# Moving key loads and value turns inside the compressing stage of a hybrid attention layer

## Chip, cores and metric

The kernel runs on one core of a Trainium2 chip. The metric is the device time of one execution in microseconds (us), lower is better. A trace of one execution, taken by the hardware profiler, tells what each engine did: PE (TensorE, matrix products), PEld (its weight loads), DVE (VectorE), ACT (ScalarE), POOL (GpSimd) and SP (SyncE, which only issues transfers and waits).

## The reference

One decoder layer on a sequence of 2048 tokens of width 1024, in float32. A combined projection feeds two token mixers: a recurrent one (RWKV-7) and a sparse attention with three branches. After them come a mixture of experts and a final gate. What matters here is the head of the sparse attention, cut from the reference:

```python
def compress(t, pos_emb, w1, w2):                 # t: 2048 tokens x 2 key heads x 64
    blocks = t[:, win] + pos_emb[None, None, :, None, :]          # 127 overlapping blocks of 32 tokens
    blocks = jnp.moveaxis(blocks, 3, 2).reshape(B, n_cmp, G, CMP_BLOCK * Dh)
    return jax.nn.gelu(blocks @ w1.astype(f32)) @ w2.astype(f32)

kcmp = compress(kc, cmp_pos_k.astype(f32), cmp_k_w1, cmp_k_w2)    # keys of the first branch
vcmp = compress(vc, cmp_pos_v.astype(f32), cmp_v_w1, cmp_v_w2)    # its values
...
gate = jax.nn.sigmoid((gate_logits + gate_b).astype(f32))
```

The second and third branch (selected blocks `ks, vs`, sliding window `kw, vw`) use their keys and values uncompressed.

## The kernel before

The program runs in stages, each a block that all engines enter and leave together: a front stage (projection and recurrent mixer, `fr_` tiles), the compressing stage (`cp_` tiles), the attention stage (`aq_` tiles), then mixing, experts and the final gate. The projection has written its columns, transposed, to a scratch `Z["z"]` in device memory, from which the compressing stage loads its inputs.

The compressing stage lies in `stage_nsa`, in the block of the `Stage` named "cp". It makes what the attention stage keeps in SBUF, in `at_` tiles: compressed keys and values (`kcmp`, `vcmp`), gates, and each full key and value split in a high and a low part, since one float32 product is made of several rounded ones. Tiles that bear on the change:

- `kv`: the input of the compression, 2 (a = 0 keys, a = 1 values) x 2 heads x 2048 per partition. Partitions 0 to 63 hold the tokens, 64 to 127 the same tokens shifted by half a block.
- `k_raw`: room for two of the four full keys (branch 0 is the window, branch 1 the selection, two heads each), 1 MiB per key, loaded as two halves of 64 partitions with the same data. `v_raw`: the full values of both branches.
- `acc`: PSUM of the first product of the compression; `tp`: four PSUM banks for values being turned (transposed); `out`: PSUM of the second product; `gp`: PSUM of the turned gates.

Each engine has an order of work written out by hand, and waits on semaphores:

- **SP** issues the loads: `kv` of the keys, `v_raw` twice, the first queries (`load_raw(sync, 0)`, `load_qf(sync, 0)`), keys 0 and 1, gate inputs, the second queries (`load_raw(sync, 1)`, which waits until POOL has split the first), then keys 2 and 3. The ACT queue issues `kv` of the values.
- **PE** makes the positional products, then two product runs of 32 steps, one for keys and one for values (L1618), then turns value banks 0 to 3 (L1604), makes the small second product (L1627, L1629), turns banks 4 to 7, and turns the gates (L1636).
- **ACT** applies Gelu to each run's result (L1659), makes the high part of eight value banks (L1663), the high part of keys 0 and 1 (L1645), the sigmoid of the gates (L1668), and the high part of keys 2 and 3.
- **DVE** follows ACT with the low parts of values (L1683) and of keys (L1678); between values 3 and 4 it copies `kcmp` and `vcmp` out of PSUM, and between keys 1 and 2 it adds the gate bias (L1693).
- **POOL** builds tables and splits the first two sets of queries (L1495, L1497).

Keys 2 and 3 are loaded where keys 0 and 1 were, so SP waits for DVE before it issues them:

```python
if i >= 2:
    sync.wait_ge(k_ok, i - 1)
```

Of the kernel before, what the change touches and what calls it, by code (L numbers as in the profile page):

```python
# [9 lines left out]
F32R = mybir.dt.float32r  # L10
I32 = mybir.dt.int32
ALU = mybir.AluOpType
# [4 lines left out]
P = 128  # L17
# [1424 lines left out]
def stage_nsa(nc, A, Z, shared, early):  # L1442
# [3 lines left out]
    with outer:  # L1446
# [53 lines left out]
        with ExitStack() as ctx:  # L1500
# [14 lines left out]
            out = st.ps("out", [P, 512])  # L1515
            tp = st.ps("tp", [P, 4, 512])
            gp = st.ps("gp", [P, NT * N_GATE])
            in_k, in_v, in_kv = st.sems("in_k", 2), st.sems("in_v", 2), st.sems("in_kv", 2)
            tabs, in_g, in_w, id_ok, hid_made, pos_ok, hid_ok, out_made, out_ok, turned, v_high, v_ok, w2_clear = (
                st.sem(n) for n in ("tabs", "in_g", "in_w", "id_ok", "hid_made", "pos_ok", "hid_ok", "out_made",  # L1520
                                    "out_ok", "turned", "v_high", "v_ok", "w2_clear"))
            k_high, k_ok, g_made, g_ok, g_done, pos_made = (st.sem(n) for n in ("k_high", "k_ok", "g_made", "g_ok", "g_done", "pos_made"))
            block = st.block()

            def load_kv(eng, a):
                row = ROW_VC if a else ROW_KC
# [4 lines left out]
            @block.sync  # L1531
            def _(sync):
                def load_k(i):
                    br, g = i // G, i % G
                    if i >= 2:
                        sync.wait_ge(k_ok, i - 1)
                    for d in range(2):
                        row = KINDS[br][0] + g * HD
                        sync.dma_start(k_raw[d * HD:(d + 1) * HD, i % 2, :], Z["z"][row:row + HD, :]).then_inc(in_k[i % 2], 16)

                load_kv(sync, 0)
                for br in range(2):
                    sync.dma_start(v_raw[:, br, :], Z["z"][KINDS[br][1]:KINDS[br][1] + P, :]).then_inc(in_v[br], 16)
                load_raw(sync, 0)
                load_qf(sync, 0)
                load_k(0)
                load_k(1)
                sync.dma_start(g_raw[:, :], Z["gate"]).then_inc(in_g, 16)
                sync.dma_start(gate_b[:, :], A["nsa_gate_b"][0].partition_broadcast(P)).then_inc(in_g, 16)
                load_raw(sync, 1)  # L1550
                load_k(2)
                load_k(3)
                for o in range(1, QF):
                    load_qf(sync, o)
# [42 lines left out]
            @block.tensor  # L1597
            def _(pe):
                def turn_v(n):
                    pe.wait_ge(in_v[n // 4], 16)  # L1600
                    if n >= 4:
                        pe.wait_ge(v_ok, n - 3)
                    for t in range(4):
                        ins = pe.transpose(tp[:, n % 4, t * P:(t + 1) * P],  # L1604
                                           v_raw[:, n // 4, (n % 4 * 4 + t) * P:(n % 4 * 4 + t + 1) * P], ident[:, :])
                    ins.then_inc(turned, 1)

                pe.wait_ge(in_w1, 16 * 8)
                for a in range(2):
                    for l in range(HALF):  # L1610
                        ins = pe.matmul(out[0:HD, POS + a:POS + a + 1], w1[:, a, l, :], pos[:, a, l:l + 1],
                                        start=(l == 0), stop=(l == HALF - 1))
                    ins.then_inc(pos_made, 1)
                for a in range(2):
                    both = acc[0:HD, a, 0:G * P].rearrange("p (g j) -> p g j", g=G)[:, :, 0:N_CMP]
                    pe.wait_ge(in_kv[a], 32)
                    for l in range(HALF):
                        ins = pe.matmul(both, w1[:, a, l, :], kv[:, a, :, l:l + CMP_STRIDE * (N_CMP - 1) + 1:CMP_STRIDE],  # L1618
                                        start=(l == 0), stop=(l == HALF - 1))
                    ins.then_inc(hid_made, 1)  # L1620
                pe.wait_ge(id_ok, 2)
                for n in range(4):
                    turn_v(n)
                pe.wait_ge(hid_ok, 2 * G)
                pe.wait_ge(in_w, 16 * 3)
                for g in range(G):
                    pe.matmul(out[:, 0:N_CMP], w2_k[:, g, :], hid[:, 0, g, :], start=(g == 0), stop=(g == G - 1))  # L1627
                for g in range(G):
                    ins = pe.matmul(out[0:N_CMP, (2 + g) * P:(2 + g) * P + HD], hid[:, 1, g, :], w2_v[:, :],  # L1629
                                    start=True, stop=True)  # L1630
                ins.then_inc(out_made, 1)
                for n in range(4, 8):
                    turn_v(n)
                pe.wait_ge(in_g, 32)
                for t in range(NT):
                    ins = pe.transpose(gp[:, t * N_GATE:(t + 1) * N_GATE], g_raw[:, t * P:(t + 1) * P],  # L1636
                                       ident[0:N_GATE, 0:N_GATE])
                ins.then_inc(g_made, 1)

            @block.scalar  # L1640
            def _(act):
                def high(i):
                    br, g = i // G, i % G
                    act.wait_ge(in_k[i % 2], 32 * (i // 2 + 1))
                    act.copy(k_hi[:, br, g, :].bitcast(F32R), k_raw[:, i % 2, :]).then_inc(k_high, 1)  # L1645

                load_kv(act, 1)
                act.dma_start(w2_v[:, :], A["cmp_v_w2"][0]).then_inc(in_w, 16)
                act.wait_ge(w2_clear, 1)
                for g in range(G):  # L1650
                    act.dma_start(w2_k[:, g, g * HD:(g + 1) * HD], A["cmp_k_w2"][0]).then_inc(in_w, 16)
                act.wait_ge(pos_made, 2)
                for a in range(2):
                    act.copy(pos_p[:, a:a + 1], out[0:HD, POS + a:POS + a + 1]).then_inc(pos_ok, 1)
                for a in range(2):
                    act.wait_ge(hid_made, a + 1)
                    act.wait_ge(pos_ok, a + 1)
                    for g in range(G):
                        act.activation(hid[:, a, g, :], acc[0:HD, a, g * P:g * P + N_CMP], ACT.Gelu_apprx_tanh,  # L1659
                                       bias=pos_p[:, a:a + 1]).then_inc(hid_ok, 1)  # L1660
                for n in range(8):
                    act.wait_ge(turned, n + 1)
                    act.copy(v2[:, n // 4, n % 4 * 4:n % 4 * 4 + 4, :, 0:HD].bitcast(F32R),  # L1663
                             tp[:, n % 4, :].rearrange("p (t g d) -> p t g d", t=4, g=G)).then_inc(v_high, 1)
                high(0)
                high(1)
                act.wait_ge(g_ok, 1)
                act.activation(gates[:, :, :], gates[:, :, :], ACT.Sigmoid).then_inc(g_done, 1)  # L1668
                high(2)
                high(3)  # L1670
                act.wait_ge(g_done, 1)

            @block.vector
            def _(dve):
                def low(i):
                    br, g = i // G, i % G
                    dve.wait_ge(k_high, i + 1)
                    dve.tensor_tensor(k_lo[:, br, g, :].bitcast(F32R), k_raw[:, i % 2, :], k_hi[:, br, g, :], ALU.subtract).then_inc(k_ok, 1)  # L1678

                for n in range(8):  # L1680
                    dve.wait_ge(v_high, n + 1)
                    at = (slice(None), n // 4, slice(n % 4 * 4, n % 4 * 4 + 4), slice(None))
                    dve.tensor_tensor(v2[at + (slice(HD, P),)].bitcast(F32R), tp[:, n % 4, :].rearrange("p (t g d) -> p t g d", t=4, g=G),  # L1683
                                      v2[at + (slice(0, HD),)], ALU.subtract).then_inc(v_ok, 1)
                    if n == 3:
                        dve.wait_ge(out_made, 1)
                        dve.tensor_copy(kcmp[:, 0:N_CMP], out[:, 0:N_CMP]).then_inc(out_ok, 1)
                        for g in range(G):
                            dve.tensor_copy(vcmp[0:N_CMP, g, :], out[0:N_CMP, (2 + g) * P:(2 + g) * P + HD]).then_inc(out_ok, 1)
                low(0)  # L1690
                low(1)
                dve.wait_ge(g_made, 1)
                dve.tensor_tensor(gates[:, :, :], gp[:, :].rearrange("p (t n) -> p t n", t=NT),  # L1693
                                  gate_b[:, :].rearrange("p (o n) -> p o n", o=1).to_broadcast([P, NT, N_GATE]),
                                  ALU.add).then_inc(g_ok, 1)
                low(2)
                low(3)
                dve.wait_ge(out_ok, 3)
# [1483 lines left out]
```

## Time and profile before

| | us |
|---|---|
| median of 3 runs | 4286.78 (4284.4 to 4288.2) |
| the profiled execution, its own time | 4284.37 |
| span of the profile, first to last instruction | 4282.6 |
| compressing stage, first to last instruction in the profile | 1533.3 to 1604.6 |

Times inside the trace count from the first instruction. PE is busy for 90% of the span as a whole, but the compressing stage has limits of its own and is read by itself. In rows of a timeline the columns are start, duration, engine, line and operation, out<-in, count, and in brackets the idle time before the row and what ended it. Rows of several instructions are merged, so a duration is that of the whole row. SPq is SP's queue, whose rows are the issues of transfers and not the transfers.

### The profile page before, as it was taken

To read this page: it belongs to the slowest core of one execution; us is meant where nothing else is said; L and a number is where in the kernel's file an instruction comes from. 1 tells how busy PE (TensorE), PEld (TensorE's weight loads), DVE (VectorE), ACT (ScalarE), POOL (GpSimd) and SP (SyncE) were. 2 spreads that over 40 slices of the span, in tenths; PEclk is the share of its full clock that TensorE was granted. 3 is DMA by queue.
4 is the path that set the end of the run, shared out by engine and by line. 5 is a ranking of instruction groups with operands and counts; after the bars stand their busy time and mean duration, and the time that the engine had idled before them with its cause. 6 is when DMAs were issued, how large, how long until landed. Compare 5 with 4: busy or idle time off the path is not lost. (4 is left out here: it accounts for less than half of the span.)

```text
span 4282.6 us, 69580 instructions
## 1 busy us (share of the span) xinstructions
PE 3866.9 (90%) x26672; PEld 3161.6 (74%) x26673; DVE 2451.2 (57%) x4164; ACT 1999.4 (47%) x3164; POOL 558.4 (13%) x857
## 2 busy tenths in 40 slices
PE   7999999999988958899888876999599999999698
PEld 5777877777767737777777765999488888888487
DVE  2555555565465427777777654444576555667465
ACT  2433333443332216666665653222276555566465
POOL 1111121111122011111111112000111000001120
PEclk9999999999999879999999988999699999999799
DMA  4534443433434250000000005433397666779442
GB/s 131 148 103 112 131 114 102 135 106 89 110 90 102 54 126 13 16 16 16 16 16 21 20 14 180 137 121 104 148 350 297 235 235 235 260 294 391 180 147 92
DMA packets 512950, 557.19 MB, mean 130 GB/s; under 512 B 106285, under 2 KB 374573, under 8 KB 511629
## 3 DMA queue, kind: packets, MB, share of 16 engines
q1 hardware_dynamic: 480084, 461.10, 34.0%
q0 software_dynamic: 16416, 59.78, 3.7%
q10 hardware_dynamic: 16176, 32.55, 2.0%
q8 instruction: 186, 3.05, 0.3%
q14 instruction: 88, 0.71, 0.1%
HBM read 439.78 MB, written 113.57 MB: 129 GB/s over the span
## 5 line engine op out<-in xcount | busy, mean ns | idle before, releaser
L555 PE MATMUL fr_fb<-fr_hT_h,fr_w_h 128*128 128x512 f32 (+1 forms) x1312 | 535.3, 408 | 11.0 <-ACT fr_zs L836 7.6
L555 PE MATMUL fr_fb<-fr_hT_r,fr_w_h 128*128 128x512 f32 (+1 forms) x1312 | 531.4, 405 | 0.0
L555 PE MATMUL fr_fb<-fr_hT_h,fr_w_r 128*128 128x512 f32 (+1 forms) x1312 | 530.8, 405 | 0.0
L1005 DVE TENSOR_TENSOR fr_w_r<-fr_w_raw,fr_w_h 128x1024 fp32r<-128x1024 f32 (+1 forms) x164 | 198.1, 1209 | 497.6 <-ACT fr_w_h L809 496.6
L2038 DVE TENSOR_TENSOR aq_p_lo<-aq_t_bank,aq_p_hi 128x512 fp32r<-128x512 f32 x412 | 283.2, 689 | 193.4 <-ACT aq_p_hi L1931 186.8
L1931 ACT CAST aq_p_hi<-aq_t_bank 128x512 fp32r<-128x512 f32 x412 | 238.8, 582 | 259.4 <-PE aq_t_bank L1838 253.1
L836 ACT COPY fr_zs<-fr_fb 128x512 f32<-128x512 f32 (+1 forms) x148 | 87.1, 589 | 503.4 <-PE fr_fb L555 503.0
L555 PEld LDWEIGHTS fr_fb<-fr_hT_h,fr_w_h 128*128 128x128 f32 (+1 forms) x1312 | 247.9, 189 | 79.4 <-ACT fr_zs L836 13.3
L555 PEld LDWEIGHTS fr_fb<-fr_hT_h,fr_w_r 128*128 128x128 f32 (+1 forms) x1312 | 248.4, 189 | 63.0 <-issue 10.6
L555 PEld LDWEIGHTS fr_fb<-fr_hT_r,fr_w_h 128*128 128x128 f32 (+1 forms) x1312 | 248.4, 189 | 62.2 <-issue 11.0
L134 PE MATMUL ex_gu<-wx_gate_w,ex_xT 128*128 128x512 f32 x1176 | 288.6, 401 | 4.2 <-DVE ex_xT L2800 4.2
L134 PE MATMUL ex_yps<-ex_down_w,ex_hidT 128*128 128x512 f32 x1176 | 285.9, 399 | 2.9 <-DVE ex_hidT L2816 2.9
L134 PE MATMUL ex_gu<-ex_up_w,ex_xT 128*128 128x512 f32 x1176 | 282.5, 396 | 0.0
L134 PEld LDWEIGHTS ex_gu<-ex_up_w,ex_xT 128*128 128x128 f32 x1176 | 220.9, 188 | 53.5
L134 PEld LDWEIGHTS ex_gu<-wx_gate_w,ex_xT 128*128 128x128 f32 x1176 | 219.1, 190 | 55.0 <-issue 3.0
L134 PEld LDWEIGHTS ex_yps<-ex_down_w,ex_hidT 128*128 128x128 f32 x1176 | 217.2, 188 | 51.6 <-DVE ex_hidT L2816 3.2
L1863 PE MATMUL aq_o_bank<-aq_p_hi,at_v 128*128 128x512 f32 x412 | 206.2, 500 | 25.8 <-ACT aq_oT L1918 25.7
L1851 PE MATMUL aq_s_bank<-at_k_hi,at_q_s 128*128 128x512 f32 (+3 forms) x544 | 203.9, 376 | 12.9 <-DVE aq_least L2031 10.2
L2795 DVE TENSOR_TENSOR wx_gate_w<-wx_raw,wx_gate_w 128x2048 fp32r<-128x2048 f32 x62 | 139.3, 2288 | 120.4 <-ACT wx_gate_w L2744 120.4
L1838 PE MATMUL aq_t_bank<-at_ident,aq_sc_odd 128*128 128x128 f32 x1144 | 186.3, 288 | 16.8 <-DVE aq_p_lo L2038 9.5
L1851 PE MATMUL aq_s_bank<-at_k_lo,at_q_s 128*128 128x512 f32 (+3 forms) x544 | 189.0, 370 | 0.0
L1910 ACT ACTIVATE aq_sc_odd<-aq_sc_odd,aq_least 128x640 f32<-128x640 f32 (+15 forms) x144 | 165.1, 1149 | 25.8 <-DVE aq_least L2031 25.3
(480 smaller groups left out, 8699.9 us busy)
## 6 DMA issues: line engine op xcount, KB each, us to landing
wx_raw<-in_w_exp_gate_up SPq DMA_DIRECT2D x64, 2048.0 KB, 10.1
fr_w_raw<-in_w_in SPq DMA_DIRECT2D x160, 512.0 KB, 3.9
wx_raw<-in_w_exp_down SPq DMA_DIRECT2D x32, 2048.0 KB, 10.8
s_z<-fr_zs SPq DMA_DIRECT2D x160, 256.0 KB
s_rows<-ex_y ACTq DMA_DIRECT2D x50, 512.0 KB, 4.6
mx_mg<-s_z SPq DMA_DIRECT2D x32, 512.0 KB, 7.6
fr_zc<-s_z SPq DMA_DIRECT2D x15, 903.0 KB, 6.7
sh_shared<-in_x SPq DMA_DIRECT2D x16, 512.0 KB, 5.4
```

The lines of the kernel that those rows point to most:

```text
L134: one = lambda a, b, first, last: pe.matmul(dst, a.bitcast(F32R), b.bitcast(F32R), start=first, stop=last)
L555: ins = pe.matmul(bank[0:cols_, :], (w_h, w_h, w_r)[p][:, k, c, 0:cols_].bitcast(F32R), (hT_h, hT_r, hT_h)[p][:, c, :].bitcast(F32R), star ...
L836: act.copy(zs[0:width(j), m % ZS, :], fb[0:width(j), n % 2, :]).then_inc(tile_out, 1)
L1005: dve.tensor_tensor(w_r[:, m % 2, :, 0:cols_].bitcast(F32R), w_raw[:, m % 2, :, 0:cols_], w_h[:, m % 2, :, 0:cols_], ALU.subtract).then_in ...
L1838: ins = pe.transpose(t_bank[:, n % 2, h * P:(h + 1) * P], sc_of(u)[:, h, at:at + P], ident[:, :])
L1851: ins = pe.matmul(dst, q_s[:, t % 2, g, h, :].bitcast(F32R), k[:, b, g, key + c:key + c + size].bitcast(F32R), start=n == 0, stop=n == 1)
L1863: ins = pe.matmul(o_bank[:, :], v2[:, b, kb, g, :].bitcast(F32R), flat(p[:, n % PT, :, :]).bitcast(F32R), start=first and p is p_hi, stop= ...
L1910: act.activation(sc[:, h, 0:size], sc[:, h, 0:size], ACT.Exp, scale=-1.0, bias=least[:, u % UR, 1 if at else 0, h:h + 1], accum_out=total[ ...
L1931: act.copy(flat(p_hi[:, n % PT, :, :]).bitcast(F32R), t_bank[:, n % 2, :]).then_inc(hi_ok, 1)
L2038: dve.tensor_tensor(flat(p_lo[:, n % PT, :, :]).bitcast(F32R), t_bank[:, n % 2, :], flat(p_hi[:, n % PT, :, :]), ALU.subtract).then_inc(lo ...
L2795: ins = dve.tensor_tensor(lo[:, half].bitcast(F32R), raw[:, p, half], hi[:, half], ALU.subtract)
```

## The change

Keys 2 and 3 are no longer loaded into `k_raw` but into `kv[:, 0]`, the input of the key compression, once the first product run has read it (`hid_made` at 1). PE turns value banks 0 to 3 between its two product runs instead of after both. ACT takes Gelu of the first run, values 0 to 3, keys 0 and 1, Gelu of the second run, values 4 to 7, keys 2 and 3, then the sigmoid; DVE follows in the same order, with the copies of `kcmp` and `vcmp` behind keys 0 and 1, and the gate bias still ahead of keys 2 and 3. Each key has a semaphore of its own for its load. No arithmetic is added or taken away.

```diff
-            in_k, in_v, in_kv = st.sems("in_k", 2), ...
+            in_k, in_v, in_kv = st.sems("in_k", 2 * G), ...
+            key_rows = lambda i: k_raw[:, i, :] if i < 2 else kv[:, 0, i - 2, :]
...
                     if i >= 2:
-                        sync.wait_ge(k_ok, i - 1)
+                        sync.wait_ge(hid_made, 1)
...
-                        sync.dma_start(k_raw[d * HD:(d + 1) * HD, i % 2, :], Z["z"][row:row + HD, :]).then_inc(in_k[i % 2], 16)
+                        sync.dma_start(key_rows(i)[d * HD:(d + 1) * HD, :], Z["z"][row:row + HD, :]).then_inc(in_k[i], 16)
...
                 for a in range(2):
+                    if a:
+                        pe.wait_ge(id_ok, 2)
+                        for n in range(4):
+                            turn_v(n)
                     both = acc[0:HD, a, 0:G * P].rearrange("p (g j) -> p g j", g=G)[:, :, 0:N_CMP]
...
                     ins.then_inc(hid_made, 1)
-                pe.wait_ge(id_ok, 2)
-                for n in range(4):
-                    turn_v(n)
...
+                hidden(0)
+                for n in range(4):
+                    values(n)
                 high(0)
                 high(1)
+                hidden(1)
+                for n in range(4, 8):
+                    values(n)
+                high(2)
+                high(3)
                 act.wait_ge(g_ok, 1)
                 act.activation(gates[:, :, :], gates[:, :, :], ACT.Sigmoid).then_inc(g_done, 1)
-                high(2)
-                high(3)
...
+                for n in range(4):
+                    value_rests(n)
                 low(0)
                 low(1)
+                dve.wait_ge(out_made, 1)
+                dve.tensor_copy(kcmp[:, 0:N_CMP], out[:, 0:N_CMP]).then_inc(out_ok, 1)
+                for g in range(G):
+                    dve.tensor_copy(vcmp[0:N_CMP, g, :], out[0:N_CMP, (2 + g) * P:(2 + g) * P + HD]).then_inc(out_ok, 1)
+                for n in range(4, 8):
+                    value_rests(n)
                 dve.wait_ge(g_made, 1)
```

`hidden`, `values` and `value_rests` are the loop bodies of before, given names.

## Rows read from the trace of the kernel before

**Rows 1.** The page: span, and PE's busy tenths in 40 slices.
```profile
span 4282.6 us, 69580 instructions
PE   7999999999988958899888876999599999999698
```

**Rows 2.** SP's own waits in 1530 to 1612: total, times, longest.
```profile
SPq L1539 <- DVE at_k_lo L1678: 20.1, 2, 19.0
```

**Rows 3.** Timeline of ACT from 1565 to 1606.
```profile
1578.75 0.61 ACT L1659 ACTIVATE cp_hid<-cp_acc,cp_pos_p 64x127 f32<-64x127 f32 x2 [13.05 <-PE cp_acc L1618]
...
1582.26 2.05 ACT L1663 CAST at_v<-cp_tp 128x512 fp32r<-128x512 f32 x4 [0.87 <-PE cp_tp L1604]
1584.18 3.73 ACT L1645 CAST at_k_hi<-cp_k_raw 128x2048 fp32r<-128x2048 f32 x2
1587.92 1.28 ACT L1668 ACT_TABLE_LOAD   x1
1591.14 0.52 ACT L1668 ACTIVATE at_gates<-at_gates 128x384 f32<-128x384 f32 x1 [1.93 <-DVE at_gates L1693]
1595.54 1.90 ACT L1645 CAST at_k_hi<-cp_k_raw 128x2048 fp32r<-128x2048 f32 x1 [3.88 <-DMA cp_k_raw<-s_z]
1600.34 1.90 ACT L1645 CAST at_k_hi<-cp_k_raw 128x2048 fp32r<-128x2048 f32 x1 [2.90 <-DMA cp_k_raw<-s_z]
```

**Rows 4.** Timeline of DVE from 1582 to 1605.
```profile
1582.88 2.48 DVE L1683 TENSOR_TENSOR at_v<-cp_tp,at_v 128x512 fp32r<-128x512 f32 x4
1586.14 4.49 DVE L1678 TENSOR_TENSOR at_k_lo<-cp_k_raw,at_k_hi 128x2048 fp32r<-128x2048 f32 x2 [0.77 <-ACT at_k_hi L1645]
1590.55 0.55 DVE L1693 TENSOR_TENSOR at_gates<-cp_gp,cp_gate_b 128x384 f32<-128x384 f32 x1
...
1602.27 2.29 DVE L1678 TENSOR_TENSOR at_k_lo<-cp_k_raw,at_k_hi 128x2048 fp32r<-128x2048 f32 x1 [2.51 <-ACT at_k_hi L1645]
```

**Rows 5.** Timeline of PE from 1551 to 1606.
```profile
1551.15 27.57 PE L1618 MATMUL cp_acc<-cp_kv,sh_shared 128*64 128x254 f32 x64 [10.85 <-DMA cp_kv<-s_z]
1578.65 1.97 PE L1604 MATMUL cp_tp<-at_ident,cp_v_raw 128*128 128x128 f32 x16
1580.54 0.71 PE L1627 MATMUL cp_out<-cp_hid,cp_w_k 64*128 64x127 f32 x4
...
1605.50 0.76 PE L1804 MATMUL aq_misc<-at_kcmp,sh_shared 64*128 64x127 f32 x2 [20.86 <-PEq L107]
```

**Rows 6.** Timeline of SP's queue: issues of transfers.
```profile
1546.53 11.01 SPq L1487 DMA_DIRECT2D sh_shared<-s_z  x2
...
1566.88 2.58 SPq L1483 DMA_DIRECT2D at_q_raw<-s_z  x4
1588.46 3.28 SPq L1539 DMA_DIRECT2D cp_k_raw<-s_z  x4
```

**Rows 7.** Timeline of POOL: where the second queries had landed.
```profile
1577.44 1.04 POOL L1495 CAST at_q_s<-at_q_raw 128x1024 fp32r<-128x1024 f32 x1 [10.58 <-DMA at_q_raw<-s_z]
```

**Rows 8.** The tile cp_k_raw, second half of key 1: issue, then time to landing.
```profile
L1539 SPq DMA_DIRECT2D cp_k_raw<-s_z x1: 597/597/597, 1559.5 to 1559.5; - x1
...
DMA to landing us min/median/max: 14.5/14.5/14.5
```

**Rows 9.** Windows: us; busy PE, PEld, DVE, ACT, POOL; granted clock, DMA share, GB/s.
```profile
1577.40:1588.40 11.00, 7.23 (x60) 5.65 (x58) 7.67 (x13) 8.76 (x13) 3.41 (x2) 0.99 0.01 1
1592.00:1602.00 10.00, 0.00 (x0) 0.00 (x0) 2.29 (x1) 3.56 (x2) 0.00 (x0) 0.50 0.99 203
1605.30:1622.20 16.90, 13.85 (x49) 11.96 (x49) 7.67 (x24) 8.88 (x22) 4.99 (x3) 0.50 0.11 32
1622.20:1639.10 16.90, 15.12 (x105) 12.93 (x104) 12.80 (x41) 12.99 (x36) 4.35 (x2) 1.00 0.06 17
1622.20:2551.00 928.80, 814.65 (x4928) 688.93 (x4927) 667.03 (x1914) 582.48 (x1304) 143.66 (x91) 0.94 0.06 16
```

More of the change, by code:

```diff
@@ L1517, in stage_nsa @@
             gp = st.ps("gp", [P, NT * N_GATE])
-            in_k, in_v, in_kv = st.sems("in_k", 2), st.sems("in_v", 2), st.sems("in_kv", 2)
+            in_k, in_v, in_kv = st.sems("in_k", 2 * G), st.sems("in_v", 2), st.sems("in_kv", 2)
             tabs, in_g, in_w, id_ok, hid_made, pos_ok, hid_ok, out_made, out_ok, turned, v_high, v_ok, w2_clear = (
@@ L1643, in high @@
                     br, g = i // G, i % G
-                    act.wait_ge(in_k[i % 2], 32 * (i // 2 + 1))
-                    act.copy(k_hi[:, br, g, :].bitcast(F32R), k_raw[:, i % 2, :]).then_inc(k_high, 1)
+                    act.wait_ge(in_k[i], 32)
+                    act.copy(k_hi[:, br, g, :].bitcast(F32R), key_rows(i)).then_inc(k_high, 1)
                 load_kv(act, 1)
@@ L1654, in _, with hidden @@
                     act.copy(pos_p[:, a:a + 1], out[0:HD, POS + a:POS + a + 1]).then_inc(pos_ok, 1)
-                for a in range(2):
+                def hidden(a):
                     act.wait_ge(hid_made, a + 1)
@@ L1660, in _, with values @@
                                        bias=pos_p[:, a:a + 1]).then_inc(hid_ok, 1)
-                for n in range(8):
+                def values(n):
                     act.wait_ge(turned, n + 1)
@@ L1677, in low, with value_rests @@
                     dve.wait_ge(k_high, i + 1)
-                    dve.tensor_tensor(k_lo[:, br, g, :].bitcast(F32R), k_raw[:, i % 2, :], k_hi[:, br, g, :], ALU.subtract).then_inc(k_ok, 1)
-                for n in range(8):
+                    dve.tensor_tensor(k_lo[:, br, g, :].bitcast(F32R), key_rows(i), k_hi[:, br, g, :], ALU.subtract).then_inc(k_ok, 1)
+                def value_rests(n):
                     dve.wait_ge(v_high, n + 1)
@@ L1684, in _ @@
                                       v2[at + (slice(0, HD),)], ALU.subtract).then_inc(v_ok, 1)
[L1685 to L1689, printed above, removed]
+                for n in range(4):
+                    value_rests(n)
                 low(0)
                 low(1)
+                dve.wait_ge(out_made, 1)
[4 more added lines that the diff above has]
+                    value_rests(n)
                 dve.wait_ge(g_made, 1)
```

## The prediction, made before the changed kernel ran

> **What bounds the kernel now.** I read the page first. PE is busy in nearly every slice, but slice 15 of the 40 shows a 5 [rows 1]; at 107 us a slice it reaches from 1499 to 1606 and holds the compressing stage, so the change is judged there and not by PE's share of the whole. The waits of SP come next: its issue of keys 2 and 3 waited 19.0 us for DVE to finish with key 0 [rows 2]. The timelines of ACT, DVE and PE then tell what ends the stage. PE's last work there ends at 1584.64 (1605.50 less an idle of 20.86) [rows 5]. From then on the stage is a chain of load, cast and subtract: DVE ends key 1 at 1586.14 + 4.49 = 1590.63, ACT waits for the load of key 2 until 1595.54 and of key 3 until 1600.34 [rows 3, 4], and DVE's last low part ends the stage at 1602.27 + 2.29 = 1604.56 [rows 4]. PE starts the attention stage at 1605.50. The windows say why the loads come so late: the DMA engines did nothing (0.01 of their time) from 1577.4 to 1588.4 and were then full (0.99, 203 GB/s) while ACT and DVE mostly waited [rows 9]. The bound at the stage's end is thus a transfer that is issued late, not an engine.
>
> **The change part by part.**
>
> *The two turns of values move.* The 64 products take 27.57 us, 13.8 a run [rows 5], so the first run ends near 1564.9. Turning banks 0 to 3 there costs PE 1.97 us [rows 5], and the second run ends at 1578.72 + 1.97 = 1580.69. Gelu follows 0.03 later and takes 0.61 [rows 3]: 1581.33. In the old order PE reached the second product at 1580.54 because the turns lay between; now it waits for Gelu and starts at about 1581.38 (0.05 for the signal, an estimate from the 0.03). So everything behind the second product is 0.84 us later: cost +0.84.
>
> *Values 0 to 3 and keys 0 and 1 move under the second run.* ACT has 2.05 us for four values and 3.73 for two keys, DVE 2.48 and 4.49 [rows 3, 4]. Key 1 lands at 1559.5 + 14.5 = 1574.0 [rows 8], so ACT ends its cast at about 1575.9 and DVE its low part at 1578.2. The second run, until 1580.69, hides all of it; without that cover it would cost up to 4.49 again. ACT and DVE now work beside the second run, which no row shows. From below that costs nothing; from above, if PE stood still whenever ACT casts, 2.05 + 3.73 = 5.8 us. The nearest row is the 27.57 itself, 64 products without a wait while the stage's other inputs were landing in SBUF, so I take zero and keep 5.8 for the range.
>
> *Values 4 to 7 and the keys behind them.* In the old order ACT's four values began at 1582.26, its two keys at 1584.18, DVE's two low parts at 1586.14, and they ended at 1590.63 [rows 3, 4]. The same rows now hold keys 2 and 3, 0.84 later: 1583.10, 1585.02, 1586.98, end at 1591.47. DVE's four value rests end at 1582.88 + 0.84 + 2.48 = 1586.20, and the gate bias (0.55, [rows 4]) ends at 1586.75, just ahead of 1586.98; so it is hidden with 0.2 to spare. The sigmoid now stands behind key 3 on ACT: 1585.02 + 3.73 = 1588.75, a table load of 1.28 and 0.52 of work [rows 3] end at 1590.6, hidden behind DVE's last low part; with that cover gone it could not cost more than those 1.8 us.
>
> *The loads of keys 2 and 3.* Their new wait, for the first product run, is over at 1564.9. SP comes to it only behind the second queries, whose four issues end at 1566.88 + 2.58 = 1569.46 [rows 6]. Behind it in SP's queue stand only further queries for the attention stage, which nobody in this stage waits for. The transfers are then queued behind keys 0 and 1 and the queries, which had landed at 1577.44 [rows 7]. A key takes 1600.34 - 1595.54 = 4.80 us [rows 3] where DMA is full, so key 2 lands near 1582.2 and key 3 near 1587.0. ACT needs them at 1585.02 and 1586.9, and DVE's second low part starts only at 1589.2, so key 3 may land until 1587.3 at no cost. That is 0.3 us of slack: each us beyond it ends the stage a us later. Upper bound: SP is held by a full queue until the queries have landed. Then key 2 lands 1595.54 - 1588.46 = 7.08 after 1577.44 [rows 3, 6], key 3 at 1589.3, and the stage ends at 1589.3 + 1.93 + 2.29 = 1593.5, 2.0 later. I take zero, since four issues in a row passed there without a hold [rows 6], and keep the 2.0 for the range.
>
> *What falls away*: all between 1590.63 and 1604.56, the loads' waits with it, 13.93 us.
>
> **Sum**: 13.93 - 0.84 = 13.09 us. The stage would end at 1591.47 and attention start near 1592.4. Nothing there hangs on an absolute time; what it issues it issues from its own start.
>
> *The clock behind the stage.* The granted clock was still 0.99 of full from 1577.4 to 1588.4, 0.50 from 1592 to 1602 while PE idled, 0.50 in the first 16.9 us of attention with PE back at work, and full after 1622.2 [rows 9]. PE's idle time shrinks from 20.9 to about 6.7 us (1585.5 to 1592.2). I take it that the clock still falls to 1.2 GHz in it and comes back as late after the restart: nothing. In the slow stretch PE made 49 products in 16.9 us, in the next one 105 [rows 9], so each us by which the rise comes sooner saves at most 1 - 49/105 = 0.53 us. The Trainium skill ("TensorE: Matmul & The Clock Gate", section on the HAM clock gate) says that the hardware watches PE's activity in its own time, free of when a kernel starts, so that the point of the rise differs from run to run; no row of this one execution shows that, and by it the sum would scatter to both sides of 13.09 instead of standing at it. The range takes a rise 3 us off either way, 1.6 us.
>
> From the profiled execution's own 4284.37 this gives 4271.3. That execution was the fastest of those shown, 2.4 below their median of 4286.78. The forecast is made for the median: 4286.78 - 13.09 = 4273.7.
>
> **The rivals.**
>
> *The clock comes back earlier* (or does not fall). For it: the idle time is a third of what it was. Against it: some 7 us of idle remain, and a restart with PE at work did not lift the clock for 16.9 us. At most 0.53 x 16.9 = 9.0 us more; as the opening also waits for ACT and DVE (7.7 and 8.9 us busy in it, [rows 9]), about 5: 4286.78 - 18 = 4268.7.
>
> *SP is held, and the loads start late again.* The stage shows it: two issues of queries took 11.01 us at 1546.53, where four usually take 2.58 [rows 6], so 11.01 - 2.58 / 4 = 10.4 of it were a hold. One such hold from 1569.46 issues key 2 at 1579.9, lands key 3 at 1591.8 and ends the stage at 1596.0: 8.5 us gained, 4278.3. Two of them in a row bring the issue back to 1588 and nothing changes: 4286.78 less the little that ACT saves. Against it: ahead of that hold lay four inputs of 1 MiB and the first queries, ahead of key 2 lie key 1 and four transfers of queries, and those four passed.
>
> *Slower: attention runs longer at 1.2 GHz.* After the opening attention takes 928.8 us at a mean clock of 0.94 [rows 9], so about 0.06 / 0.5 = 12% of it, 111 us, is spent at the lower level, in stretches set by how PE's pauses fall. Shifted by 13 us and with another start, they could fall worse. At 0.53 us each, 25 us more at the lower level eat the gain, and 41 us more make the kernel 0.2% slower, 4295.4. Against it: the order of work inside attention is untouched.
>
> **How the numbers follow.** About 0.2% of the time, 8.6 us, is what a measurement of this kernel can tell from no change. The forecast, a gain of 10.5 to 15, has 0.66; the earlier clock 0.13; a held SP 0.15, of which two thirds end within 8.6 us of before; a slower attention or another loss 0.06, most of it slower. Faster by over 0.2% is thus 0.66 + 0.13 + 0.05 - 0.02 for the scatter of a median (the three runs span 3.8) = 0.82, within it 0.14, slower 0.04. The predicted time is the forecast's, 4273.7. The range goes down to the earlier clock, 4268, and up past the single hold (4278.3), the loads' bound (2.0) and the slowed run (5.8, 4279.5), with 1.5 us of scatter, to 4281; the double hold and the slower side, and a clock that never falls, are left out.
>
> **What the changed profile would show.** PE: 16 turns between the two runs of L1618, the second product near 1581.4. SP: the loads of keys 2 and 3 issued at about 1569.5 and not 1588. DMA busy on from 1576 to near 1589. ACT: keys 0 and 1 cast by 1576, no wait for a load at key 2, at most a few tenths at key 3. DVE: its last low part ends near 1591.5, right behind the one before, and attention starts near 1592.4. Granted clock: a dip behind the stage and a rise some 17 us after the restart. The prediction is wrong if SP's issue is held, if ACT waits for key 3 for over half a us, if the second product run takes more than 13.8 us, or if attention, from its first product to its last, takes another time than before by more than 3 us.

## The result, and the profile after

The changed kernel takes 4263.71 us (median of 8 runs, one of them, 5491 us, disturbed and left out of the comparison and of all figures below) against 4284.1 for the kernel before (8 runs, the three of the table among them): a ratio of 0.9961, 95% interval 0.995 to 0.9973. It is faster, by 0.3 to 0.5%. The median lies 10.0 us under the forecast of 4273.7 and 4.3 under the low end of the range, 4268. The profiled execution took 4263.31, 21.1 less than the one of before.

Absolute times don't compare directly between the two traces, because the changed one's compressing stage begins 7.2 us earlier (its first instruction, SP's issue of `kv`, at 1526.15 against 1533.3), behind front code that the change doesn't touch. So the chain is read from the stage's own start. The timelines (columns as in [rows 3]) of the changed kernel answer to [rows 5]: PE has its 16 turns between two separate product runs.

```profile
1545.02 13.90 PE L1623 MATMUL cp_acc<-cp_kv,sh_shared 128*64 128x254 f32 x32 [11.88 <-DMA cp_kv<-s_z]
1558.86 1.97 PE L1605 MATMUL cp_tp<-at_ident,cp_v_raw 128*128 128x128 f32 x16
1560.75 13.86 PE L1623 MATMUL cp_acc<-cp_kv,sh_shared 128*64 128x254 f32 x32
1575.32 0.71 PE L1629 MATMUL cp_out<-cp_hid,cp_w_k 64*128 64x127 f32 x4 [0.71 <-ACT cp_hid L1661]
1576.34 1.97 PE L1605 MATMUL cp_tp<-at_ident,cp_v_raw 128*128 128x128 f32 x16
...
1586.35 2.04 PE L1818 MATMUL aq_misc<-at_kcmp,sh_shared 64*128 64x127 f32 x8 [6.94 <-PEq L107]
```

ACT answers to [rows 3]. Values 0 to 3 and keys 0 and 1 now stand under the second run (1560.75 to 1574.61). It waits for loads there, 1.22 and 2.79 us, at no cost, and no longer at keys 2 and 3: 3.78 us for both, in one row.

```profile
1558.96 0.62 ACT L1661 ACTIVATE cp_hid<-cp_acc,cp_pos_p 64x127 f32<-64x127 f32 x2 [24.27 <-PE cp_acc L1623]
1559.55 2.05 ACT L1666 CAST at_v<-cp_tp 128x512 fp32r<-128x512 f32 x4
1562.82 1.90 ACT L1647 CAST at_k_hi<-cp_k_raw 128x2048 fp32r<-128x2048 f32 x1 [1.22 <-DMA cp_k_raw<-s_z]
1567.52 1.90 ACT L1647 CAST at_k_hi<-cp_k_raw 128x2048 fp32r<-128x2048 f32 x1 [2.79 <-DMA cp_k_raw<-s_z]
1574.65 0.61 ACT L1661 ACTIVATE cp_hid<-cp_acc,cp_pos_p 64x127 f32<-64x127 f32 x2 [5.24 <-PE cp_acc L1623]
1577.04 2.05 ACT L1666 CAST at_v<-cp_tp 128x512 fp32r<-128x512 f32 x4 [1.77 <-PE cp_tp L1605]
1578.95 3.78 ACT L1647 CAST at_k_hi<-cp_kv 128x2048 fp32r<-128x2048 f32 x2
1582.75 1.28 ACT L1680 ACT_TABLE_LOAD   x1
1584.04 0.52 ACT L1680 ACTIVATE at_gates<-at_gates 128x384 f32<-128x384 f32 x1
```

DVE answers to [rows 4]: the last two low parts run back to back and end the stage at 1580.92 + 4.49 = 1585.41.

```profile
1569.44 2.29 DVE L1688 TENSOR_TENSOR at_k_lo<-cp_k_raw,at_k_hi 128x2048 fp32r<-128x2048 f32 x1 [2.40 <-ACT at_k_hi L1647]
...
1577.66 2.48 DVE L1693 TENSOR_TENSOR at_v<-cp_tp,at_v 128x512 fp32r<-128x512 f32 x4 [0.66 <-ACT at_v L1666]
1580.06 0.55 DVE L1707 TENSOR_TENSOR at_gates<-cp_gp,cp_gate_b 128x384 f32<-128x384 f32 x1
1580.92 4.49 DVE L1688 TENSOR_TENSOR at_k_lo<-cp_kv,at_k_hi 128x2048 fp32r<-128x2048 f32 x2 [0.31 <-ACT at_k_hi L1647]
```

SP's queue answers to [rows 6]: keys 2 and 3 are issued right behind the second queries, four issues in 2.53 us, with no hold. In SP's own waits the 19.0 us of [rows 2] are gone.

```profile
1550.65 2.53 SPq L1540 DMA_DIRECT2D cp_k_raw<-s_z  x4
...
1560.22 2.58 SPq L1483 DMA_DIRECT2D at_q_raw<-s_z  x4
1562.85 2.53 SPq L1540 DMA_DIRECT2D cp_kv<-s_z  x4
```

The windows (columns as in [rows 9]) show the DMA engines full (1.08, 0.93) until the last key has landed, at 1580.8, and idle behind it; the gap of [rows 9], a DMA share of 0.01 for 11 us, is gone. The clock still falls once PE has no work left in the stage (0.91 in the second window, 0.50 in the third), and the restart at 1586.35 runs 14.5 us at half clock.

```profile
1560.00:1571.00 11.00, 11.00 (x32) 4.29 (x31) 6.33 (x6) 5.40 (x6) 0.20 (x1) 1.00 1.08 215
1571.00:1582.50 11.50, 7.70 (x49) 4.82 (x47) 5.82 (x10) 6.08 (x8) 3.39 (x2) 0.91 0.93 191
1582.50:1586.00 3.50, 0.00 (x0) 0.00 (x0) 2.91 (x2) 2.04 (x3) 0.00 (x0) 0.50 0.00 0
1586.30:1600.80 14.50, 11.60 (x39) 9.90 (x40) 6.07 (x21) 6.95 (x18) 4.86 (x3) 0.50 0.13 37
1600.80:1615.00 14.20, 13.98 (x96) 12.00 (x96) 11.02 (x37) 12.74 (x35) 0.09 (x1) 1.00 0.07 20
```

The stage, from its first instruction to the attention stage's first PE product, took 72.19 us before and 60.20 after: 12.0 less. The remaining 9.1 of the 21.1 lie elsewhere: 7.2 in the front, 1.9 behind. That is the question of the experiments.

### The profile page after: what moved, and what is told of

Read it like the earlier page. It is cut to its first block and busy times, and to the rows that moved or that the text cites. A ratio compares the mean times of both kernels' runs of the same rounds, so it can differ in the third digit from the quotient of the medians.

```text
span 4261.5 us, 69580 instructions
## 1 busy us (share of the span) xinstructions
PE 3860.9 (91%) x26672; PEld 3155.9 (74%) x26673; DVE 2450.8 (58%) x4164; ACT 1998.8 (47%) x3164; POOL 549.2 (13%) x857
```

## The experiments

Two questions: which part of the change makes the stage shorter, and what the rest of the difference is. On the first, one theory holds that the early loads make the gain, its rivals that the order makes most or all of it. On the second, one theory holds that the front's 7.2 us are scatter of unchanged code, its rival that the changed program has a faster front. All experiments compute all that the reference asks for.

### Both kernels again

No edit. `before_again`, `after_again` and `after_third` are timed against the kernel before once more; the other three are single profiled runs.

> The kernel before, run and profiled once more. In the two profiles so far the front stage, whose code the change does not touch, ended at 1533.3 us (before) and 1526.2 us (changed): 7.2 of the 21.1 us between the spans. Theory A, scatter: where the front stage ends differs from one execution to the next by how PE's clock happens to fall, whatever the kernel. Then this profile may end it anywhere from 1525 to 1535, its compressing stage again takes 72 us from first instruction to the first of the next stage, and its time is within 0.2% of the kernel before. Theory B, the change itself shortens the front stage: then the front ends at 1532 to 1534 here.

> The changed kernel, run and profiled once more. Theory A, scatter: the front stage ends anywhere from 1525 to 1535, the compressing stage takes 60 us again (12 less than before), and the ratio to before over all its runs stands for a gain of 11 to 15 us, 0.9965 to 0.9974. Theory B, the change shortens the front stage: the front ends near 1526 again and the ratio stands for 19 to 21 us, 0.9951 to 0.9956.

> The changed kernel a third time, beside the three below on one chip. Scatter theory: the compressing stage takes 59.8 to 60.3 us again, the front stage ends anywhere from 1524 to 1534 us, and its runs spread over some 15 us as those of the kernel before do; ratio 0.9955 to 0.9975. If instead the change also shortens the front stage, it ends at 1524 to 1527 a third time, whereas the kernel before ends it both near 1526 and near 1533.

> The kernel before, profiled a third time for its front stage. It ended at 1533.3 and 1525.6 us in its two profiles, and at 1526.1, 1524.8 and 1525.8 in three of the changed kernel. Scatter: anywhere from 1524 to 1535. The change shortens the front stage: above 1530, with the 1525.6 a rare case. Compressing stage 72 to 73.5 us either way.

> The kernel before, profiled a fourth time. Scatter: front stage anywhere from 1524 to 1535. The change shortens the front stage: above 1530. Compressing stage 72 to 73.5 us either way.

> The changed kernel, profiled a fourth time. Scatter: front stage anywhere from 1524 to 1535. The change shortens the front stage: 1524 to 1527 a fourth time. Compressing stage 59.5 to 60.3 us either way.

From the timelines of the eight profiles, the two first ones among them, in us (the stage again runs from its first instruction to attention's first PE product; "rest" is the span less the two columns before it):

| | own time | front ends at | compressing stage | rest |
|---|---|---|---|---|
| before | 4284.37 | 1533.3 | 72.19 | 2677.1 |
| before_again | 4277.42 | 1525.6 | 73.29 | 2676.7 |
| before_third | 4281.59 | 1533.3 | 72.25 | 2674.2 |
| before_fourth | 4287.11 | 1533.0 | 72.51 | 2679.8 |
| after | 4263.31 | 1526.1 | 60.20 | 2675.2 |
| after_again | 4265.06 | 1524.8 | 59.86 | 2678.6 |
| after_third | 4262.03 | 1525.8 | 59.60 | 2674.9 |
| after_fourth | 4269.03 | 1531.5 | 60.33 | 2675.5 |

The stage is 72.56 on average before and 60.00 after, with no overlap: 12.56 us gained. The front ends early or late in both kernels: 1525.6 in before_again, 1531.5 in after_fourth, which rules out that the changed kernel's front always ends early. The first instruction of the stage in these two, from SP's queue:

```profile
1525.56 0.59 SPq L1528 DMA_DIRECT2D cp_kv<-s_z  x1
```

```profile
1531.53 0.59 SPq L1529 DMA_DIRECT2D cp_kv<-s_z  x1
```

The windows from 1000 to 1500 of these two show what goes with such a difference. The granted clock is 0.97 in the execution with the early front and 0.95 in the one with the late one, whichever kernel it is:

```profile
1000.00:1500.00 500.00, 455.48 (x5065) 352.41 (x5062) 278.30 (x429) 171.47 (x311) 81.07 (x191) 0.97 0.34 88
```

```profile
1000.00:1500.00 500.00, 455.06 (x4995) 354.39 (x4995) 277.22 (x428) 170.32 (x310) 82.03 (x188) 0.95 0.34 87
```

Before and after have the same pair, 0.95 and 0.97, and with it 7.2 us between their fronts:

```profile
1000.00:1500.00 500.00, 455.86 (x4992) 355.68 (x4988) 276.65 (x426) 170.33 (x309) 83.22 (x190) 0.95 0.34 87
```

```profile
1000.00:1500.00 500.00, 453.81 (x5058) 351.43 (x5055) 277.50 (x429) 171.48 (x311) 81.24 (x190) 0.97 0.34 88
```

The same holds for all fourteen profiles of this case, those of the six experiments below with them: where this window has 0.96 or 0.97, the front ends at 1524.8 to 1526.2, and where it has 0.94 or 0.95, at 1531.5 to 1538.1. Five of the six experiments are built on the changed kernel, and four of these five have the late front. So the early front does not belong to the change; that the clock is what moves it is read from this coincidence and was not tested by an edit.

The timed runs say how wide this is. The kernel before, in the 89 runs against which these kernels were timed, has a mean of 4282.8 us, a standard deviation of 5.9 and goes from 4268.4 to 4294.4. The changed kernel, 31 runs, has a mean of 4268.4, a deviation of 5.4 and a median of 4266.3. The means differ by 14.4, with a standard error of 1.2 (5.9 / 9.4 and 5.4 / 5.6, in squares): 12.6 of the stage and 1.8 for all else, 1.5 standard errors and so not told from nothing. The two timed repeats gave 0.9964 (0.9952 to 0.9976) and 0.997 (0.9958 to 0.9982) for the changed kernel, 0.9992 (0.9981 to 1.0004) for the copy of before. The fronts' averages over four (1531.3 and 1527.05) are not told apart by so few; a small bias stays possible.

### The loads alone, and the order alone

The loads alone: the kernel before, with keys 2 and 3 loaded over `kv`, and every engine's order as it was.

```diff
+            key_rows = lambda i: k_raw[:, i, :] if i < 2 else kv[:, 0, i - 2, :]
...
                     if i >= 2:
-                        sync.wait_ge(k_ok, i - 1)
+                        sync.wait_ge(hid_made, 1)
```

> Only the loads are changed: keys 2 and 3 go over the key input and are issued after the first product run; PE, ACT and DVE keep the old order. Theory L, the late loads are the bound at the stage's end: the loads are issued some 20 us earlier and most of the 12 us are gained, compressing stage at 60 to 62 us. Theory O, the order of ACT and DVE is the second bound: values, keys 0 and 1, the gate bias and the sigmoid still stand ahead of keys 2 and 3 behind the second product run, so ACT casts key 2 only after the sigmoid, 7.5 us behind the start of key 0's cast, and DVE's last low part ends 6 us earlier than before and not 13; compressing stage at 65 to 66.5 us. I expect theory O.

Measured: stage 66.25, as theory O had it, so 6.3 of the 12.6 us; ratio 0.9983 (0.997 to 0.9997). ACT's timeline shows what is left: ACT held the sigmoid ahead of key 2, and waited 1.93 us for its gate bias, which stands behind key 1 on DVE.

```profile
1584.27 3.73 ACT L1646 CAST at_k_hi<-cp_k_raw 128x2048 fp32r<-128x2048 f32 x2
1588.02 1.28 ACT L1669 ACT_TABLE_LOAD   x1
1591.23 0.52 ACT L1669 ACTIVATE at_gates<-at_gates 128x384 f32<-128x384 f32 x1 [1.93 <-DVE at_gates L1694]
1591.66 3.68 ACT L1646 CAST at_k_hi<-cp_kv 128x2048 fp32r<-128x2048 f32 x2
```

All keys had landed by then, as this kernel's window from 1589 to 1599 has a DMA share of 0.00:

```profile
1589.00:1599.00 10.00, 0.00 (x0) 0.03 (x1) 6.69 (x4) 4.59 (x5) 0.17 (x1) 0.50 0.00 0
```

The order alone: the changed kernel, with keys 2 and 3 loaded over keys 0 and 1 as before, once DVE has finished with them.

```diff
-            key_rows = lambda i: k_raw[:, i, :] if i < 2 else kv[:, 0, i - 2, :]
+            key_rows = lambda i: k_raw[:, i % 2, :]
...
                     if i >= 2:
-                        sync.wait_ge(hid_made, 1)
+                        sync.wait_ge(k_ok, i - 1)
```

> Only the order of PE, ACT and DVE is changed; keys 2 and 3 are loaded where keys 0 and 1 were, after DVE is done with those, as before. Theory L, the key input as a place for the loads is what gains: without it the issue waits for DVE and much of the 12 us is lost, compressing stage at 64 us or more. Theory Q, the transfers' own queue is the bound: in the changed kernel the transfers of keys 2 and 3 stood behind queries until 1571.6 us, and DVE's first low part was done at 1567.1 and its second at 1571.7, so the issue that waits for these reaches a queue that is just running dry; key 3 lands at most 1 us later than in the changed kernel, compressing stage at 60 to 61.5 us. I expect theory Q: the early issue is worth next to nothing once the order is changed.

Measured: stage 60.04, ratio 0.9954 (0.9936 to 0.9971): all of the gain. DVE is done with key 0 under the second product run, so SP's wait is short; the stage begins at 1525.6, and the issue in SP's timeline at

```profile
1566.62 5.82 SPq L1540 DMA_DIRECT2D cp_k_raw<-s_z  x4
```

Keys 2 and 3 are then cast with a gap of some 0.2 us at most (3.93 for both, against 3.73 in [rows 3]) and subtracted without one, in the timelines of ACT

```profile
1578.30 3.93 ACT L1647 CAST at_k_hi<-cp_k_raw 128x2048 fp32r<-128x2048 f32 x2
```

and DVE of the same kernel:

```profile
1580.26 4.49 DVE L1688 TENSOR_TENSOR at_k_lo<-cp_k_raw,at_k_hi 128x2048 fp32r<-128x2048 f32 x2 [0.31 <-ACT at_k_hi L1647]
```

So the parts don't add up: loading over `kv` is worth 6.3 us in the old order and nothing (60.04 against 60.00) in the new one.

### The turns back behind both runs

Within the order, is it the turns between the runs, or the keys ahead of the values? This kernel is the changed one with turns 0 to 3 behind both runs, and keys 0 and 1 ahead of all values on ACT and, likewise, on DVE.

```diff
                 for a in range(2):
-                    if a:
-                        pe.wait_ge(id_ok, 2)
-                        for n in range(4):
-                            turn_v(n)
...
+                pe.wait_ge(id_ok, 2)
+                for n in range(4):
+                    turn_v(n)
...
                 hidden(0)
-                for n in range(4):
-                    values(n)
                 high(0)
                 high(1)
                 hidden(1)
-                for n in range(4, 8):
+                for n in range(8):
                     values(n)
```

> The changed kernel with the turns of values 0 to 3 back behind both product runs, as in the kernel before; the loads over the key input stay, and ACT and DVE take keys 0 and 1 under the second run but values 0 to 3 behind it. Theory T, the moved turns hide 2 us of PE and 2 us of ACT: the stage gets 1.5 to 2 us longer, 61.5 us or more. Theory G, Gelu's way to the second product was covered by the turns and is bare in the changed kernel (+0.84 in the forecast), and key 3's landing 54 to 55 us after the stage's start bounds the end anyway: the stage takes 59 to 60.2 us, no longer than the changed kernel. I expect G: the moved turns are worth nothing.

Measured: stage 60.60, ratio 0.9968 (0.9957 to 0.998), between the two expectations. In PE's timeline the second product no longer waits for Gelu:

```profile
1586.21 0.71 PE L1628 MATMUL cp_out<-cp_hid,cp_w_k 64*128 64x127 f32 x4
```

In ACT's it waits 1.71 us for key 3, so the transfers end the stage:

```profile
1589.85 1.93 ACT L1646 CAST at_k_hi<-cp_kv 128x2048 fp32r<-128x2048 f32 x1
1593.49 1.90 ACT L1646 CAST at_k_hi<-cp_kv 128x2048 fp32r<-128x2048 f32 x1 [1.71 <-DMA cp_kv<-s_z]
```

So moving the turns is worth about 0.6 us at most. Against the loads alone (66.25) this order gains 5.65 us, by keys 0 and 1 under the second run and by the sigmoid behind the last keys, and these two were not run apart. An estimate from the rows of the loads alone: with the sigmoid moved, ACT could have gone on to key 2 at 1588.0, and DVE, free at 1590.64 + 0.55 = 1591.19, would have begun its last two low parts there and not at 1593.57. That is 2.4 us for the sigmoid, and leaves 3.3 for the keys under the run.

### Can the stage be shorter still?

The first run starts 17.7 to 18.9 us into the stage, since its input shares the DMA engines. Three kernels move transfers: both inputs of the compression first in SP's queue; the second queries behind the keys (and POOL's split of them in the attention stage); and both.

```diff
                 load_kv(sync, 0)
+                load_kv(sync, 1)
...
-                load_kv(act, 1)
```

> The changed kernel with one more move: the value input of the compression is issued by SP right behind the key input, not by ACT beside it, so the first product run gets its 2 MiB alone. Theory P, the chain of products is the bound of the stage: the first run starts near 12 us after the stage's first instruction, not near 18.7, and the stage ends some 6 us earlier. Theory D, the sum of the transfers is: key 3 still lands 54 to 55 us after the stage's start, ACT waits for it, and the stage is at most 1 us shorter than the 60 of the changed kernel. I expect D: 59 to 60 us.

```diff
-                load_raw(sync, 1)
                 load_k(2)
                 load_k(3)
+                load_raw(sync, 1)
...
                 split_q(pool, 0)
-                split_q(pool, 1)
...
+                split_q(pool, 1)
```

> The changed kernel with another move: the second queries are issued behind keys 2 and 3, and POOL splits them at the start of the attention stage instead of in this one. Theory D alone, the sum of the transfers bounds the stage: key 3 lands 4 us earlier and the stage ends 4 us earlier. Theory P and D together, both chains end at the same time in the changed kernel: key 3 lands 4 us earlier but values 4 to 7 and Gelu still stand before its cast, and the stage stays at 59.5 to 60.3 us. I expect the latter.

> Both moves together. If products and transfers are two bounds that end together, only this one gains: the first run starts near 12 us, key 3 lands near 50.6, the stage takes 55 to 56.5 us, 4 to 5 less than the changed kernel, and the time is 0.9943 to 0.9963 of the kernel before. If something else bounds it, the stage stays at 59 to 60.

Measured: stages of 61.30, 60.29 and 58.60 us, ratios 0.9971 (0.996 to 0.9982), 0.9972 (0.996 to 0.9983) and 0.9961 (0.9948 to 0.9974). Expected were 59 to 60, 59.5 to 60.3 and 55 to 56.5, so the first and the last missed. With the inputs first, run 0 started 13.6 us into the stage instead of 18.9, but the work behind gave it back. In PE's timeline the second product waits 1.47 us for Gelu, which stands behind key 1's cast on ACT, and 16 turns take 3.67 us instead of 1.97:

```profile
1578.19 1.22 PE L1630 MATMUL cp_out<-cp_hid,cp_w_k 64*128 64x127 f32 x4 [1.47 <-ACT cp_hid L1661]
1580.09 3.67 PE L1606 MATMUL cp_tp<-at_ident,cp_v_raw 128*128 128x128 f32 x16
```

ACT waits for key 3:

```profile
1589.66 1.90 ACT L1648 CAST at_k_hi<-cp_kv 128x2048 fp32r<-128x2048 f32 x1 [2.23 <-DMA cp_kv<-s_z]
```

The window about the turns has a clock of 0.57:

```profile
1577.00:1585.00 8.00, 6.81 (x37) 6.36 (x37) 5.51 (x8) 3.48 (x7) 3.41 (x2) 0.57 1.08 222
```

With the queries last ACT no longer waited for a key, but here too the turns were slow, at a clock of 0.57 from 1583 to 1587:

```profile
1583.62 3.44 PE L1604 MATMUL cp_tp<-at_ident,cp_v_raw 128*128 128x128 f32 x16
```

In these kernels PE paused 1.47, 0.70 and, with both moves, 1.70 us ahead of the second product, and the clock fell in this pause or within a us behind it; in the changed kernel it paused 0.71 us, and the clock stayed at full until PE's work there was done. Why it fell after 0.70 us here and not after 0.71 there is open.

With both moves key 3, issued at 1565.0, landed 21.8 us later, 53.3 into the stage, where 50.6 were expected. Cast and low part behind it (1.90 + 2.29) would allow an end at 57.5. The stage's last low part ended at 57.67, and it did not wait for key 3, as DVE's row shows: both low parts ran back to back, behind key 2's cast, and this stood on ACT behind the values and the slow turns (3.67, clock 0.57 from 1577 to 1585). So two chains end within 0.2 us of each other there: earlier transfers alone would gain next to nothing, and faster turns alone 0.2 us at most. The 1.4 us by which the stage is shorter don't show in the time: 4267.54, against 4268.13 for the changed kernel measured beside it. The tile `cp_kv` of this kernel, its last issue and the time to landing, then DVE's row:

```profile
L1540 SPq DMA_DIRECT2D cp_kv<-s_z x1: 599/599/599, 1565.0 to 1565.0; - x1
...
DMA to landing us min/median/max: 21.8/21.8/21.8
```

```profile
1586.71 4.50 DVE L1687 TENSOR_TENSOR at_k_lo<-cp_kv,at_k_hi 128x2048 fp32r<-128x2048 f32 x2 [0.56 <-ACT at_k_hi L1647]
```

No version tried is shown to beat the changed kernel; the order alone equals it with less edited.

## Why the prediction was right in the stage and wrong in the time

Times are from the stage's start (1533.31 before, 1526.15 after), set against the forecast.

- **The turns and the second product.** Forecast at 48.07 (1581.38); measured at 49.17. The order, Gelu's way (0.71 us idle for it) and the runs are as forecast; 1.03 of the 1.10 come from run 0, which started 18.87 in instead of 17.84, as its input landed later. Over four profiles each the starts average 18.50 in the changed kernel and 18.17 before.
- **ACT and DVE beside the second run.** No slowing: 13.86 against 13.90 for the run without them. The 5.8 us bound did not occur. The Trainium skill ("SBUF — State Buffer", section "Who interferes with whom") says that PE and ACT never wait on another engine's traffic; these two rows agree for PE, and for ACT the cast of a key, 1.90 us beside the run and 1.90 in [rows 3].
- **The loads.** SP was not held; key 3 was issued at 1564.8 and landed 16.0 us later, at 1580.8 (54.7 in). It was forecast at 53.7 (1587.0), so it came with the key input's lateness and no more. ACT took keys 2 and 3 without a gap here; in two of the three other profiles of the changed kernel it waited 0.42 and 0.89 us for key 3, so the 0.3 us of slack are about what there is. The 0.89 is over the half us that the prediction had set, in the profile whose first run began earliest (17.69 in) and whose stage was the shortest, 59.60. The rival of a held SP was not seen: the four issues took 2.53 us in all four. Its price was a little high: of the 11.01 us in [rows 6] the held issue took 10.35 and the other 0.62, so the hold was 9.7 us and not 10.4; nothing hangs on it.
- **The end.** Forecast 58.16, measured 59.26: later by the same 1.10. So the gain was 12.0 us in this pair and 12.56 over the four each, against 13.09. The gate bias and the sigmoid are hidden as said (1580.06, and 1584.56 ahead of 1585.41).
- **The clock behind the stage.** It fell, and rose 14.5 us after the restart, 14.7 to 15.0 in the other three profiles of the changed kernel, against 16.8 in the first profile of before and 14.3 to 16.4 in its other three. That is 1.1 us sooner on average, worth 0.6 us at the prediction's 0.53 a us and within its 3 us either way; the rival of an early rise was not seen. From attention's first product to the next stage's it took 979.5 us before and 976.2 after, averaged over four (977.3 to 982.8 and 974.8 to 977.6). The prediction had set 3 us as the bound; whether these 3.3 are more than scatter is open: the later stages took 2.4 more, so the whole rest came out 0.9 shorter, and the six experiments' kernels took 972.1 to 980.0 for the same stretch.
- **The step that failed** is the base and its scatter: "The forecast is made for the median: 4286.78 - 13.09", with "1.5 us of scatter" at the upper end of the range and, at the lower, only the 0.7 between the early clock's 4268.7 and 4268. Three runs spanning 3.8 us looked firm, but 89 runs have a mean of 4282.8 and a deviation of 5.9. From that base the same gain gives 4282.8 - 13.1 = 4269.7, and 31 runs of the changed kernel have a mean of 4268.4. So the base was 4.0 too high and the scatter, which was taken for 1.5, is over 5 for a run. The measured median of 4263.71 is lower still: the seven runs kept have a mean of 4265.4, the 24 later ones 4269.3. These 3.9 us are 1.6 standard errors (2.5), so they are not told from scatter. The Trainium skill ("TensorE: Matmul & The Clock Gate", section on the HAM clock gate) says that the clock's rise is variable from run to run of one kernel. The front's windows agree that the clock differs from run to run (0.97 and 0.95 with the same program). The prediction had allowed for that in the 3 us about the restart alone, and not in the 1500 us of work ahead of the change.
- **What the parts are worth** was told as one sum, with the stage's end bound by "a transfer that is issued late, not an engine". The runs show that it is nearly all the order: the wait of SP is long only as long as DVE comes to key 0 late, and with the old order of the engines the early transfer brought 6.3 of the 12.6 us.

## What to carry to other kernels

Two edits that remove the same lateness (an earlier load, and an earlier end of the buffer's last reader) don't add up, so each is run alone; here the reorder alone, without the second buffer, gave everything. A forecast of some ten us on four thousand is made for the stage, and the whole time's base needs many runs, since the scatter of untouched stages can be half the gain and more (7.2 us at the front's end here, against 12.6 gained). Transfers that are moved ahead of others are paid by those others: what must land before the last cast sets a floor, and beside it stands the chain of the engines, which here ended within 0.2 us of it.

## What the runs showed of the hardware

The product runs don't follow the granted clock. In the changed kernel the first 4 us of run 0 have 0.50 (1.2 GHz), the second window, inside it, 1.00 (2.4 GHz), and products start at the same rate, 10 in 4 us and 18 in 7:

```profile
1545.00:1549.00 4.00, 3.98 (x10) 2.00 (x11) 0.00 (x0) 0.00 (x0) 0.00 (x0) 0.50 1.03 278
1551.00:1558.00 7.00, 7.00 (x18) 2.55 (x17) 0.00 (x0) 0.00 (x0) 1.21 (x2) 1.00 1.15 263
```

The turns do follow it: 16 take 1.97 us at full clock, 3.67 in the kernel with the inputs first, where the window shows 0.57. What limits the products, whose moving operand is read with a stride, was not tried.
